# A split-weight encoder step: in each half unit, all products with the high half of the weights first, then those with the low half behind a wait of their own

### Which function is being tuned?

```python
h = x @ w_in                                  # 2048 -> 5124, feeds RG-LRU, band and forgetting attention
x = LN1(alpha * x + concat(rms(y_A), rms(y_B), rms(y_C)) @ w_out)      # 2048 -> 2048
x = LN2(alpha * x + square(relu(x @ w_up)) @ w_down)                   # 2048 -> 8192 -> 2048
```

### Which lines change?

The order of the products in a half unit becomes: for each k the two products with `WH[k]`, and after all eight k the eight products with `WL[k]`. A unit starts when `hi_done` has reached its number; the wait for `lo_done` stands between the two groups of the first half unit (m = 0). The number of products, their operands and the sum that each bank takes are the same. The cut below shows one caller; all others change in the same way.

```diff
+            def hi_products(s, m, k, F, bank, first, again=False):
+                for p in range(2):
+                    pe.matmul(PS[:, bank, 0:HALF], WH[s][:, k, 128 * m:128 * m + 128], F[p][:, k, :], start=(first and p == 0), stop=False, skip_group_check=again)
+
+            def lo_product(s, m, k, F, bank, again=False):
+                return pe.matmul(PS[:, bank, 0:HALF], WL[s][:, k, 128 * m:128 * m + 128], F[0][:, k, :], start=False, stop=(k == UK - 1), skip_group_check=again)
+
             def unit_product(u, F, bank, first=True):
                 for m in range(2):
                     for k in range(UK):
-                        mm = block_product(u % 2, m, k, F, bank + m, first and k == 0, k == UK - 1, again=not first)
+                        hi_products(u % 2, m, k, F, bank + m, first and k == 0, again=not first)
+                    if m == 0:
+                        pe.wait_ge(lo_done, u + 3)
+                    for k in range(UK):
+                        mm = lo_product(u % 2, m, k, F, bank + m, again=not first)
                 mm.then_inc(unit_done, 1)
...
-            def half_products(s, m, F, bank, ready=None):
+            def half_products(s, m, F, bank, n):
                 for k in range(UK):
-                    ...
-                    for n, (w, x) in enumerate(((a, F[0]), (a, F[1]), (b, F[0]))):
-                        mm = pe.matmul(PS[:, bank, 0:HALF], w, x[:, k, :], start=(k + n == 0),
-                                       stop=(k == UK - 1 and n == 2))
+                    hi_products(s, m, k, F, bank, k == 0)
+                if m == 0:
+                    pe.wait_ge(lo_done, n + 3)
+                for k in range(UK):
+                    mm = lo_product(s, m, k, F, bank)
                 return mm
...
             def superblock(g, n, q, su=None, b=0):
                 for j, (F, bank, before) in enumerate(...):
-                    pe.wait_ge(lo_done, n + j + 3)
+                    pe.wait_ge(hi_done, n + j + 2)
...
                     for m in range(2):
-                        mm = half_products((q + j) % 2, m, F, bank + m)
+                        mm = half_products((q + j) % 2, m, F, bank + m, n + j)
```

More of the change, by code:

```diff
@@ L2788, in _ @@
                     z_products(1)
-                pe.wait_ge(lo_done, a + 3)
+                pe.wait_ge(hi_done, a + 2)
                 jj, gg = IN_A[a - 3]
@@ L2824, in _ @@
                 for s, (F, bank, count) in enumerate(((F6, 0, 4), (F5, 2, 1), (F7, 4, 2), (F3, 2, 3), (F4, 4, 5))):
-                    pe.wait_ge(lo_done, n + s + 3)
+                    pe.wait_ge(hi_done, n + s + 2)
                     if g == 0:
@@ L2955, in lower @@
                 for k in ks:
-                    a, b = WH[s][:, k, 128 * m:128 * m + 128], WL[s][:, k, 128 * m:128 * m + 128]
                     y_h, y_l = (YB[:, k, c] if k < NH else YH[:, UK + k, c]), YL[:, UK + k, c]
-                    for n, (w, x) in enumerate(((a, y_h), (a, y_l), (b, y_h))):
-                        mm = pe.matmul(PS[:, 2 * m + s, 0:HALF], w, x, start=(k + n == 0), stop=(k == UK - 1 and n == 2))
+                    for n, x in enumerate((y_h, y_l)):
+                        pe.matmul(PS[:, 2 * m + s, 0:HALF], WH[s][:, k, 128 * m:128 * m + 128], x, start=(k + n == 0), stop=False)
+                if ks[0] == 0 and m == 0:
+                    pe.wait_ge(lo_done, N_O2 + v + 3)
+                for k in ks:
+                    y_h = YB[:, k, c] if k < NH else YH[:, UK + k, c]
+                    mm = pe.matmul(PS[:, 2 * m + s, 0:HALF], WL[s][:, k, 128 * m:128 * m + 128], y_h, start=False, stop=(k == UK - 1))
                 if ks[-1] == UK - 1:
@@ L2980, in variance @@
                 mm.then_inc(ln_var, 1)
-            def half_products(s, m, F, bank, ready=None):
+            def half_products(s, m, F, bank, n):
                 for k in range(UK):
-                    if ready is not None:
-                        pe.wait_ge(ready[0], ready[1] + k)
-                    a, b = WH[s][:, k, 128 * m:128 * m + 128], WL[s][:, k, 128 * m:128 * m + 128]
-                    for n, (w, x) in enumerate(((a, F[0]), (a, F[1]), (b, F[0]))):
-                        mm = pe.matmul(PS[:, bank, 0:HALF], w, x[:, k, :], start=(k + n == 0),
-                                       stop=(k == UK - 1 and n == 2))
+                    hi_products(s, m, k, F, bank, k == 0)
[3 more added lines that the diff above has]
+                    mm = lo_product(s, m, k, F, bank)
                 return mm
             sum_c(0)
-            pe.wait_ge(lo_done, N_O2 + 3)
+            pe.wait_ge(hi_done, N_O2 + 2)
             for m in range(2):
@@ L3001, in _ @@
             pe.wait_ge(yv, 10)
-            pe.wait_ge(lo_done, N_O2 + 1 + 3)
+            pe.wait_ge(hi_done, N_O2 + 1 + 2)
             lower(1, 0, range(NH))
@@ L3010, in _ @@
             for v in range(2, 16):
-                pe.wait_ge(lo_done, N_O2 + v + 3)
+                pe.wait_ge(hi_done, N_O2 + v + 2)
                 if v == 8:
@@ L3025, in half_group @@
                 for s, F in enumerate((F1, F2)):
-                    pe.wait_ge(lo_done, g * 2 + (N_1A + s + 3))
+                    pe.wait_ge(hi_done, g * 2 + (N_1A + s + 2))
                     if isinstance(it, int) and g == 0:
@@ L3035, in half_group @@
                             pe.wait_ge(c00_add, I_C00 + g)
-                        mm = half_products(s, m, F, 2 * s + m)
+                        mm = half_products(s, m, F, 2 * s + m, g * 2 + (N_1A + s))
                         if m or s == 0:
@@ L3053, in _ @@
                 bank = (0, 4, 2, 6)[a - 28]
-                pe.wait_ge(lo_done, N_1A + a + 3)
+                pe.wait_ge(hi_done, N_1A + a + 2)
                 for m in range(2):
@@ L3059, in _ @@
                         pe.wait_ge(c00_add, I_C00 + 14)
-                    mm = half_products(a % 2, m, (F1, F2)[j], bank + m)
+                    mm = half_products(a % 2, m, (F1, F2)[j], bank + m, N_1A + a)
                     if m or j == 0:
@@ L3088, in first_products @@
                 for a, (j, b) in enumerate(P_A):
-                    pe.wait_ge(lo_done, su * U_SUPER + (N_S + a + 3))
+                    pe.wait_ge(hi_done, su * U_SUPER + (N_S + a + 2))
                     if a < 2:
@@ L3095, in first_products @@
                     for m in range(2):
-                        mm = half_products(a % 2, m, (F1, F2)[j], 4 + 2 * (a % 2) + m)
+                        mm = half_products(a % 2, m, (F1, F2)[j], 4 + 2 * (a % 2) + m, su * U_SUPER + (N_S + a))
                     mm.then_inc(unit_done, 1)
@@ L3105, in _ @@
             for a, (j, b) in enumerate(P_F):
-                pe.wait_ge(lo_done, N_F + a + 3)
+                pe.wait_ge(hi_done, N_F + a + 2)
                 if a < 2:
@@ L3112, in _ @@
                 for m in range(2):
-                    mm = half_products(a % 2, m, (F1, F2)[j], 4 + 2 * (a % 2) + m)
+                    mm = half_products(a % 2, m, (F1, F2)[j], 4 + 2 * (a % 2) + m, N_F + a)
                 mm.then_inc(unit_done, 1)
@@ L3127, in _ @@
                     for m in range(2):
-                        mm = half_products((j + 1) % 2, m, F, bank + m)
+                        mm = half_products((j + 1) % 2, m, F, bank + m, n + j)
                     mm.then_inc(unit_done, 1)
@@ L3155, in _ @@
             for v, (i, _) in enumerate(P_E):
-                pe.wait_ge(lo_done, N_E + v + 3)
+                pe.wait_ge(hi_done, N_E + v + 2)
                 if v == 3:
@@ L3163, in _ @@
                         pe.wait_ge(d_ev[m], v)
-                    mm = half_products((v + 1) % 2, m, F4F if i else F2, 2 * m + v % 2)
+                    mm = half_products((v + 1) % 2, m, F4F if i else F2, 2 * m + v % 2, N_E + v)
                     mm.then_inc(unit_done if m else d_m0, 1)
```

### What does the profiler show before the change?

How to read it: one execution, slowest core, us unless ns; L and a number is a source line. 1 busy time by engine, 2 the same in 40 slices (tenths; PEclk the granted TensorE clock), 3 DMA queues, 4 the chain that set the end, 5 groups by cost and what they waited for, 6 DMA issues and landing times.

```text
span 2237.5 us, 38354 instructions
## 1 busy us (share of the span) xinstructions
PE 2218.7 (99%) x16387; PEld 2176.0 (97%) x16387; DVE 1712.6 (77%) x1303; ACT 1029.9 (46%) x990; POOL 216.7 (10%) x269
## 2 busy tenths in 40 slices
PE   9999999999999999999999999999999999999998
PEld 9999999988889999999999999999999999999997
DVE  5767999984576765777778777778778778878887
ACT  4534656643453646644443444364344345235333
POOL 2000211200202022000000000001001001001001
PEclk9999999999999999999999999999999999999999
DMA  8665565574424476565444444577788678659765
GB/s 303 226 212 172 180 218 165 180 271 158 137 94 158 181 259 235 186 230 187 158 161 174 181 165 152 204 260 216 210 240 242 163 238 247 198 168 296 228 212 180
DMA packets 119349, 450.12 MB, mean 201 GB/s; under 512 B 14016, under 2 KB 38248, under 8 KB 80688
## 3 DMA queue, kind: packets, MB, share of 16 engines
q1 hardware_dynamic: 76272, 358.22, 44.4%
q0 software_dynamic: 16432, 47.92, 11.6%
q10 hardware_dynamic: 26512, 42.05, 5.1%
HBM read 371.12 MB, written 78.59 MB: 201 GB/s over the span
## 4 chain that ended last, share of the span: by engine, by line
PE 91%; DVE 4%; ACT 2%; DMA 1%; issue 1%; ACTq 0%; DVEq 0%
PE psum L2989 58%; PE psum L2731 19%; PE psum L2959 5%; PE psum L514 4%; DMA raw<-in_w_down 1%; PE psum L2934 1%; PE psum L2800 1%; PE psum L2884 1%; DVE w_lo L2089 1%; PE psum L2900 1%; DVE x_e_lo L2229 1%; PE psum L3151 0%; PE psum L2751 0%; ACT w_hi L1462 0%; DVE w_lo L2216 0%
## 5 line engine op out<-in xcount | busy, mean ns | idle before, releaser
L2989 PE MATMUL psum<-x_e_hi,w_hi 128*128 128x288 f32 x1600 | 474.3, 296 | 1.5 <-DVE w_lo L2089 1.3
L2989 PE MATMUL psum<-x_e_hi,w_lo 128*128 128x288 f32 x1600 | 474.2, 296 | 0.0
L2989 PE MATMUL psum<-x_e_lo,w_hi 128*128 128x288 f32 x1600 | 466.7, 292 | 0.0
L2989 PE MATMUL psum<-x_b_hi,w_hi 128*128 128x288 f32 x1536 | 455.3, 296 | 1.3 <-DVE w_lo L2095 0.8
L2989 PE MATMUL psum<-x_b_hi,w_lo 128*128 128x288 f32 x1536 | 455.3, 296 | 0.0
L2989 PE MATMUL psum<-x_b_lo,w_hi 128*128 128x288 f32 x1536 | 447.9, 292 | 0.0
L2989 PEld LDWEIGHTS psum<-x_e_lo,w_hi 128*128 128x128 f32 x1600 | 304.8, 191 | 0.0
L2989 PEld LDWEIGHTS psum<-x_e_hi,w_hi 128*128 128x128 f32 x1600 | 300.7, 188 | 2.7 <-DVE w_lo L2089 2.6
L2989 PEld LDWEIGHTS psum<-x_e_hi,w_lo 128*128 128x128 f32 x1600 | 300.0, 187 | 0.0
L2989 PEld LDWEIGHTS psum<-x_b_lo,w_hi 128*128 128x128 f32 x1536 | 292.8, 191 | 0.1
L2989 PEld LDWEIGHTS psum<-x_b_hi,w_hi 128*128 128x128 f32 x1536 | 288.6, 188 | 2.3 <-issue 1.9
(11 more groups left out here) (416 smaller groups left out, 4742.1 us busy)
## 6 DMA issues: line engine op xcount, KB each, us to landing
raw<-in_w_down SPq DMA_DIRECT2D x61, 1024.0 KB, 6.8
raw<-in_w_up SPq DMA_DIRECT2D x54, 1024.0 KB, 5.5
raw<-in_w_in SPq DMA_DIRECT2D x31, 1024.0 KB, 6.4
a_even<-in_w_down SPq DMA_DIRECT2D x30, 1024.0 KB, 7.5
raw<-in_w_out SPq DMA_DIRECT2D x24, 1024.0 KB, 4.8
a_even<-in_w_up SPq DMA_DIRECT2D x24, 1024.0 KB, 5.4
h_scratch<-c_tile ACTq DMA_DIRECT2D x48, 288.0 KB, 2.1
down_scratch<-c_tile POOLq DMA_DIRECT2D x45, 288.0 KB, 4.7
```

What stands on the lines that cost most here:

```text
L2989: mm = pe.matmul(PS[:, bank, 0:HALF], w, x[:, k, :], start=(k + n == 0), stop=(k == UK - 1 and n == 2))
```

### What were the times without the change?

| | |
|---|---|
| time, median of 3 | 2239.8 us (2237.31 to 2240.25) |
| profiled execution | 2239.29 us, span 2237.5 us |
| TensorE products busy | 2218.7 us, 99% of the span |
| TensorE weight loads busy | 2176.0 us, 97% |
| VectorE busy | 1712.6 us, 77% |
| ScalarE busy | 1029.9 us, 46% |
| granted TensorE clock, mean | 0.999 |
| products with a low half of the weights | 3584 on line 2989, 1120 on line 2731, 256 on line 2959 |

### What was predicted before the run?

The prediction took TensorE to bound the kernel: 2239.8 us less 2.6 us of waits for the low half gave 2237.2 us, put at 2237.8 us because part returns as later waits, with a range of 2233 to 2243 us.

### Did it help?

The edit hardly moved the run time (+0.14%).

The changed kernel takes 2242.87 us (median; 2240.83 to 2243.56), the one before 2239.23 us in the same comparison: a ratio of 1.0014, with a 95% interval of 1.0008 to 1.0020. It is slower, by 0.14%. The profiled execution has a span of 2241.2 us (before: 2237.5 us).

The account below looks back on a forecast made before the run.

Parts of the forecast that it names:

- TensorE bounds the kernel and runs without a break: Where the change acts: products busy for 99% of the span; 6048 in the long loop at 132.5 ns each.
- all borders between units of the long loop: Waits at the borders of the loop's 126 units: at most 0.2 ns of each product, about 1.4 us in all.
- the added wait is free: One wait mid-stream in each of about 305 units, normally satisfied long before; expected to cost nothing.
- The danger that was named: Strongest way to slower: about 305 waits each expose a 187 ns weight load, adding 57 us; slower by over 0.2%: 0.16.
- all waits for the low half go away: Whole run: TensorE's waits for the low half, 2.6 us together, each covered by sixteen high-half products lasting 2.1 us.
- later waits: In the transitions, where VectorE is the limit, part of the gain returns: likeliest 2237.8 us instead of 2237.2 us.
- the change removes no product and no weight load: TensorE's work stays the same; the gain comes only where it now stands waiting for the low half, 2.6 us.

### Why was the prediction wrong?

**The main cause.** The kernel became slower, 2242.87 instead of 2239.23 us (ratio 1.0014, interval 1.0008 to 1.0020), because the new order pulls apart the three products of one k (one of eight row tiles), which read x at the same k of its tiles. Before, three products in a row did so, and the typical half unit of 24 products took 3173 ns; after, two in a row among the high products and one among the low ones, and it took 3193 ns. Over all 607 half units that is 7.8 us. With the new order alone, without the later wait, the kernel took 2246.73 us where the one before took 2238.76 us. That x is what counts is shown by four runs: with no two neighbours on one k the half unit took 3200 ns, with all products on the x of k = 0 and the weights still changing 3160 ns, triples in which the weights change at other steps stayed at 3173 ns, and pairs of high and low weights on one x, followed by single products, took the 3193 ns of the changed kernel's pairs. It holds for the six pairs of x tiles that 502 of the 607 half units read; on the other tiles the order made no difference to speak of (below).

**That TensorE bounds the kernel and runs without a break: right,** and it is why half a nanosecond per product could be seen at all. Between 900 and 1500 us the products fill the whole stretch in both kernels, 4532 of them before and 4513 after. (The prediction put all borders between units of the long loop at about 1.4 us; its own rows give 801.16 us less 6048 times 132.26 ns, 1.3 us.)

**That the added wait is free: right.** The prediction judged by the borders between units, which cost next to nothing. With the old order and the new waits the half units stayed at 3173 ns, and the kernel took 2237.58 us (0.9992 of before, 0.9983 to 1.0002). The danger that was named, a weight load exposed at each wait and 57 us lost, did not come.

**That all waits for the low half go away: right; their size was too small.** The prediction summed the listed waits to 2.6 us and let 0.6 us of it come back as later waits. None came back into the list, and by the starts of the products in the two traces the shorter waits gave back 4.6 us; the kernel with the new order and the old wait was 3.9 us slower than the changed one. The list counts idle time only from the modelled end of the product before, about 296 ns after its start, while in an unbroken stream the next one starts after some 132 ns; so each listed wait is about 0.16 us too short, and very short ones are not listed at all. The half units with the five listed waits became 3.31 us shorter together, three whose waits were not listed 0.57 us, and their neighbours 0.76 us.

**The step that failed: "the change removes no product and no weight load", and so the pace was left out of the sum.** The sum took 132.5 ns per product for a property of the product. It is one of the order as well. With the two terms as the traces gave them the sum would have been 2239.2 + 7.8 - 4.6 = 2242.4 us, against 2242.87 us. That the measured time still lies within the stated 2233 to 2243 us is luck: no term of the prediction leads there. The trace of before held a hint: from start to start the three steps of a triple took 134.6, 129.1 and 133.1 ns on average, so the pace was not the same for every neighbour. (With other products at the three places the steps were the same, so they go by the place in the triple and not by the weights.) And the groups that read x from a tile laid out otherwise had another pace: the units on `x1_e4`, whose high and low x are two halves of the columns of one tile, took 3200 ns a half unit before, and 3198 to 3203 ns after.

**What stays open.** Why the steps are 7, 27 and 40 ns a half unit for groups of two, three and 24 (16, 64 and 96 cycles at the 2.4 GHz that was granted) is not settled; a saving per neighbour on the same k would have given 13 ns for the pairs if it gives 27 ns for the triples. Eleven half units in a row, from 78 to 113 us of the changed kernel's trace, did come to 3186 or 3187 ns, but on tiles (`x1_b00` and `x1_b10`) that gave 3193 ns before and after them, so the order of k is not the whole rule. The output projection reads its high and low parts from tiles in which k starts 2304 bytes apart instead of 1152. Its half units took 3160 ns on the first 288 columns of each row and 3200 ns on the second 288, the same in either order of the products; so the address of x plays a part, but which property of it was not tried.

### What carries over to other kernels?

When one engine is busy for 99% of the span, a new order of its instructions is itself a term of the sum: count the products in a long stretch without waits before and after, since half a nanosecond on some 15,000 products was worth more than all waits that the change removed. Here products that read x at the same k were best left next to each other, whatever their weights, though not on every tile. Splitting a wait and moving one part into the stream cost nothing here, so such a change can be judged by what it lets start earlier, as long as the order of the products stays.

### What did the runs show of the hardware that was not expected?

- Products of the same shape and count (128x128 weights, 288 columns, each with its own weight load) took 3160 to 3200 ns for 24, that is 131.7 to 133.3 ns each, at the same granted clock (1.00), depending on the order in which they read x and on where in its tile it lies; the order of the weights made no difference that these runs show.
- The Trainium skill, on the page "TensorE: Matmul & The Clock Gate" in "Wait — 56ns, not 53.3ns?", puts the distance of two products at their columns over 2.4 GHz plus about 2.5 ns, which for 288 columns would be an estimate of 122.5 ns. The traces here do not agree: the typical half unit never came below 131.7 ns a product. Each product here has a weight load of its own (188 ns on average, beside the products), and no run here shows what that adds.
- A satisfied semaphore wait between two products, with weight loads in flight around it, did not show in the pace at all: 4532 products in 600 us without it and 4532 with one in every 48 products.
